# Hybrid attention layer: rotary rows turned as dense tiles, folded q and k, attention sums inverted over 128 partitions by way of DRAM, a new order at the start, no barrier ahead of the merge, post-norm read from PSUM

### Which function is being tuned?

```python
h = rmsnorm(x, pre_norm)
parts = split(h @ w_in)                      # w_in (1024, 11264)
# A: 3 groups of 8 heads of 64, dilation 1, 4, 16; rotary on the first 16 of 64 dims
for g in range(3):
    q, k = rope_partial(heads(parts[3*g])), rope_partial(heads(parts[3*g+1]))
    out_g, lse_g = banded attention along the dilated subsequence, |i-j| <= 64
out_a = sum_g softmax_g(lse_g) * out_g
# B: 8 heads of 64, each grid row of 64 tokens sees 8 rows x 16 columns, with a position bias
out_b = neighbourhood_attention(q, k, v, rpb)
# C: 4 heads of 128 into the 256 memory tokens
out_c = cross_attention(q, *split(rmsnorm(mem, mem_norm) @ w_mem_kv))
y = sum_b sigmoid(logits_b + bias_b) * ((out_b * silu(g_b)) @ w_branch_b)   # 3 branches
x = x + rmsnorm(y @ w_out, post_norm)
```

### What does the change do?

- Rotary: no permutation matmul. ScalarE evicts q and k blocks straight to their place, folded so that the tokens of one residue class are adjacent (scores then read q and k without strides). When all four blocks of a tensor are there, 6 DMAs gather its 2x16 rotary rows (and the swapped ones) into dense tiles of 128x512, VectorE does two multiplications and one addition on them, and 2 DMAs write them back. 24 such turns stand for 96. Projections run two pairs ahead of their attention (three q/k slots in place of two).
- Sums: one row per head is spread by DMA over 128 partitions (128x32 for A, 128x8 or 128x4 for B and C), inverted there, written to DRAM and read back broadcast. GpSimd multiplies. A deferred list (`later`, `tick`) places these steps some slots behind each other.
- The gates of A move from stage A into the last two pairs of stage B. The bias tables come masked from the host (NEG), and GpSimd's multiplications for them go.
- Start: other order of projections, weights admitted at other tiles, the rotary tables later, a Sqrt ahead of the loop.
- Merge: PSUM pairs used in turns of four, each step waits for its own banks only, the drained tail of B/C runs between merge steps. Weight slots are 8 in place of 10.
- End: squares and the scaled product are read from PSUM, without a copy to SBUF; 6 buffers of x in place of 3, 3 of out in place of 2.

```diff
-AORD = ((0, 1, 2), (2, 1, 0))
+AORD = ((0, 2, 1), (0, 2, 1))
-NW = 10
+NW = 8
+NXO = 6
+NON = 3
+NFIN = 3
+MPAIR = ((4, 5), (6, 7), (2, 3), (0, 1))
...
+    def later(self, slots, f):
+
+        self.waiting.append([slots, f])
+
+    def tick(self):
+        due = [w for w in self.waiting if w[0] <= 1]
+        self.waiting = [[s - 1, f] for s, f in self.waiting if s > 1]
+        for _, f in due:
+            f()
...
+    def rope_gather(w, which):
+
+        i = P.turn("rot", 2)
+        k = P.count("rot")
+        r = dict(w=w, which=which, slot=w % 3, i=i, k=k, use=(k + 1) // 2, aev=P.qk_ready[w, which, 3],
+                 g=subs[w][1], back=rot_of[i])
...
+        P.add("gather", j=r)
+        return r
+
+    def rope_chain(w, which, d1=2, d2=3):
+        def f():
+            r = rope_gather(w, which)
+            P.later(d1, lambda: P.add("rot", j=r))
+            P.later(d2, lambda: P.add("scatter", j=r))
+        return f
...
+    def a_final(hf, jj):
...
+        P.add("aden", j=r)
+        P.later(1, lambda: P.add("arec", j=r))
...
+        P.later(2, lambda: P.add("aback", j=r))
+        P.later(4, prods)
...
     for w in range(12):
...
+        dense = qk_groups(w + 2, 0) + vl + qk_groups(w + 2, 1)
...
+        P.later(1, lambda: P.add("fden", j=r))
+        P.later(2, lambda: (P.add("frec", j=r), P.add("fscr", j=r)))
+        P.later(3, lambda: P.add("fback", j=r))
+        P.later(4, prod)
...
+        if it in AFTER:
+            P.allow(AFTER[it], after=it)
+        if it == 15:
             P.allow(len(P.specs), after=15)
...
-            elif kind == "late":
-                l = a["j"]
-                pe.wait_ge(c_sem["perm"], 16)
-                pe.wait_ge(s_aev, max(l["fa"], l["rope"]["aev"]))
-                pe.wait_ge(s_dev, l["fd"])
-                e.matmul(bank(l["bank"]), lhsT=perm[:, :], rhs=qbs[l["rope"]["iq"]], start=True,
-                         stop=True).then_inc(s_dg, 1)
...
+                elif g == "qk":
...
+                        dst = dst.rearrange("p (r m) -> p m r", r=dil)[:, tb * nm:(tb + 1) * nm, :]
+                        o = o.rearrange("p (m r) -> p m r", r=dil)
+                    e.activation(out=dst, in_=o, func=AF.Copy).then_inc(s_aev, 1)
...
+            elif kind == "rot":
+                r = a["j"]
+                ti = {0: 0, 1: 1, 2: 2}[r["g"]]
+                dve.wait_ge(s_gat[r["i"]], 96 * r["use"])
...
+                for k in range(2):
+                    e.tensor_tensor(out=rt[k], in0=rots[r["i"]][k], in1=ropeT[ti][k], op=ALU.mult).then_inc(s_rm, 1)
+                dve.wait_ge(s_rm, 2 * r["k"])
+                e.tensor_tensor(out=rots[r["i"]][0], in0=rt[0], in1=rt[1], op=ALU.add).then_inc(s_rot, 1)
...
-            elif kind == "finrec":
-                q = a["j"]
-                tD = FT[q["j"]["i"]][0][:, q["o"]:q["o"] + 256]
-                dve.wait_ge(s_ae, q["j"]["ae"])
-                e.reciprocal(out=tD, in_=tD).then_inc(s_rec, 1)
+            elif kind == "frec":
+                r = a["j"]
+                c = cB[r["i"]][:, 0:8 if r["zkind"] == "B" else 4]
+                dve.wait_ge(s_fden[r["i"]], r["den_n"])
+                e.reciprocal(out=c, in_=c).then_inc(s_frec, 1)
...
+            elif kind == "gather":
+                r = a["j"]
+                src, i = qk[r["slot"]][r["which"]], r["i"]
+                R, Rs = rots[i]
+                sp.wait_ge(s_aev, r["aev"])
...
+                for h in range(2):
+                    o = 64 * h
+                    e.dma_start(out=R[o:o + 64, :], in_=src[o:o + 16, :]).then_inc(s_gat[i], 16)
+                    e.dma_start(out=Rs[o:o + 32, :], in_=src[o + 8:o + 16, :]).then_inc(s_gat[i], 16)
+                    e.dma_start(out=Rs[o + 32:o + 64, :], in_=src[o:o + 8, :]).then_inc(s_gat[i], 16)
+            elif kind == "scatter":
+                r = a["j"]
+                dst = qk[r["slot"]][r["which"]]
+                sp.wait_ge(s_rot, r["k"])
+                for h in range(2):
+                    o = 64 * h
+                    e.dma_start(out=dst[o:o + 16, :], in_=rots[r["i"]][0][o:o + 64, :]).then_inc(
+                        s_back[r["slot"]][r["which"]], 16)
...
+            elif kind == "fden":
+                r = a["j"]
+                i = r["i"]
+                sp.wait_ge(s_ae, r["ae"])
+                if r["zkind"] == "B":
+                    for h in range(2):
+                        e.dma_start(out=cB[i][64 * h:64 * h + 64, :], in_=dS[i][64 * h:64 * h + 1, :]).then_inc(s_fden[i], 16)
+                else:
+                    e.dma_start(out=cB[i][:, 0:4], in_=dS[i][0:1, :]).then_inc(s_fden[i], 16)
...
+                e.dma_start(out=scr_f[i:i + 1, 0:128 * n_].rearrange("o (p c) -> (o p) c", p=128),
+                            in_=cB[i][:, 0:n_]).then_inc(s_fscr[i], 16)
...
-                e.activation(out=osbs[i][:, nh * 512:(nh + 1) * 512], in_=bank(2 * (tt % 3) + nh),
-                             func=AF.Copy).then_inc(s_oc, 1)
...
+            e.activation(out=sqd[i], in_=o_bank(tt), func=AF.Square, accum_out=stat2[:, i:i + 1]).then_inc(s_ss, 1)
```

More of the change, by code:

```diff
@@ L119, in __init__ @@
         self.ring = {}
+        self.waiting = []
         self.specs = []
@@ L222, in sb @@
+    scr_f = nc.dram_tensor("scr_f", [NFIN, 1024], F32).ap()
     def sb(name, shape, dt):
[L223 to L231, removed]
+        return nc.sbuf_tensor(name, list(shape), dt).__enter__()
@@ L232, in build @@
+    hT = sb("hT", [128, 8, S], BF16)
+    za = sb("za", [128, 4, S], BF16)
+    ring = [sb("ring%d" % i, [128, 2048], BF16) for i in range(NW)]
+    accn = sb("accn", [128, 2, S], F32)
+    accd = sb("accd", [128, 2, S], F32)
     zc = accn[:, :, :].bitcast(BF16).rearrange("p j (a s) -> p (j a) s", a=2)
     zb = accd[:, :, :].bitcast(BF16).rearrange("p j (a s) -> p (j a) s", a=2)
-    memT = sb("memT", [128, 8, 256], BF16).__enter__()
-    ident = sb("ident", [128, 128], BF16).__enter__()
-    twos = sb("twos", [128, 128], BF16).__enter__()
@@ L237, in build @@
-    epsT = sb("epsT", [128, 1], F32).__enter__()
-    mb_sb = sb("mb_sb", [128, 24], F32).__enter__()
+    zs = (za, zb, zc)
+    memT = sb("memT", [128, 8, 256], BF16)
+    ident = sb("ident", [128, 128], BF16)
+    twos = sb("twos", [128, 128], BF16)
+    epsT = sb("epsT", [128, 1], F32)
+    mb_sb = sb("mb_sb", [128, 24], F32)
+    stat = sb("stat", [128, 4, 3], F32)
+    cA = sb("cA", [128, 32], F32)
+    cB = [sb("cB%d" % i, [128, 8], F32) for i in range(NFIN)]
+    pt = sb("pt", [128, NPB, 1024], BF16)
@@ L239, in build, with at @@
+    ps = [pt[:, i, :].rearrange("p (h x) -> p h x", h=2) for i in range(NPB)]
+    maskA = sb("maskA", [128, 2, 512], BF16)
+    kmT = sb("kmT", [128, 4, 256], BF16)
+    vm = sb("vm", [128, 2, 512], BF16)
     psall = nc.psum_tensor("psall", [128, 8 * 512], F32).__enter__()
+    arena = sb("arena", [128, 75264 // 2], BF16)
+    def at(off, size, dt):
+        v = arena[:, off // 2:(off + size) // 2]
+        return v if dt is BF16 else v.bitcast(dt)
     def bank(i):
         return psall[:, i * 512:(i + 1) * 512]
[L244 to L263, removed]
+    QK0 = (16384, 0, 8192)
+    qk = [[at(QK0[i] + 4096 * which, 4096, BF16) for which in range(2)] for i in range(3)]
+    vAs = [at(o, 8192, BF16).rearrange("p (t n) -> p t n", t=16) for o in (32768, 24576)]
@@ new lines, in build @@
+    ropeT = [[at(40960 + 2048 * (2 * g + k), 2048, F32) for k in range(2)] for g in range(3)]
+    rots = [[at(53248 + 1024 * (2 * i + k), 1024, BF16) for k in range(2)] for i in range(2)]
+    rt = [at(57344 + 2048 * k, 2048, F32) for k in range(2)]
+    ebr = [at(o, 5888, BF16).rearrange("p (h w q) -> p h w q", h=2, w=NE) for o in (40960, 52992)]
+    rps = [at(o, 3072, F32) for o in (46848, 49920)]
+    dS = [at(58880 + 4096 * i, 2048, F32) for i in range(NFIN)]
+    tN = [at(60928 + 4096 * i, 2048, F32) for i in range(NFIN)]
@@ L264, in build @@
+    gts = [at(71168 + 2048 * i, 2048, F32) for i in range(2)]
     qcs = [memT[:, 2 * i:2 * i + 2, :].rearrange("p c n -> p (c n)") for i in range(4)]
@@ L266, in build @@
     sqs = [za[:, i, :].bitcast(F32) for i in range(4)]
[L267 to L286, removed]
@@ L288, in build @@
-    zs = (za, zb, zc)
+    hbs = [pt[:, i, :] for i in range(4)]
+    gbc, gbm = qk[2][0].bitcast(F32), qk[2][1].bitcast(F32)
+    yT = at(0, 32768, BF16).rearrange("p (c s) -> p c s", c=8)
+    sgs = [at(32768 + 2048 * i, 2048, F32) for i in range(4)]
+    tts = [at(40960 + 2048 * i, 2048, F32) for i in range(4)]
+    uu = at(49152, 2048, F32)
+    wbs = [at(52992 + 4096 * i, 4096, BF16).rearrange("p (c n) -> p c n", c=4) for i in range(3)]
+    gpost = at(65280, 4096, F32)
+    hflat = hT[:, :, :].rearrange("p c s -> p (c s)")
@@ L327, in build @@
             for s, sn in ((2, "v"), (0, "q"), (1, "k")):
[L328 to L334, removed]
-    for hf in range(2):
[L336 to L342, removed]
```

(209 more changed lines are left out.)

832 lines of the change are left out of this document (306 added, 526 removed).

### What did one profiled run look like?

One profiled execution on the slowest core, in us unless ns is written; L12 is line 12 of the kernel. 1 busy time (PEld: TensorE's weight loads), 2 busy tenths in 40 slices (PEclk: granted clock), 3 DMA queues, 4 the chain that ended last, 5 costly groups with the idle time before them and its releaser, 6 DMA issues.

```text
span 1144.3 us, 18268 instructions; the slowest of 8 cores (1133.5 to 1144.3 us)
## 1 busy us (share of the span) xinstructions
PE 995.8 (87%) x6151; PEld 495.4 (43%) x6256; DVE 658.6 (58%) x821; ACT 508.7 (44%) x763; POOL 379.3 (33%) x334
## 2 busy tenths in 40 slices
PE   3579999999889998888879987877799999999995
PEld 2344555554455554643334433322244444444442
DVE  4376457668773778664758676777722222222366
ACT  4365654333346444434645654544332222222474
POOL 1045243345554434555331111111343434333200
PEclk9799999999999999988999998998999999999998
DMA  9697021120231404822201114100430407000287
GB/s 225 184 145 96 8 38 20 19 38 1 30 45 15 43 1 43 112 43 51 44 17 19 19 19 55 20 1 1 56 56 1 56 1 99 12 1 1 71 268 269
DMA packets 66073, 64.21 MB, mean 56 GB/s; under 512 B 2688, under 2 KB 59008, under 8 KB 65920
## 3 DMA queue, kind: packets, MB, share of 16 engines
q0 software_dynamic: 55200, 30.41, 21.6%
q1 hardware_dynamic: 10784, 32.64, 9.0%
HBM read 85.06 MB, written 8.39 MB: 82 GB/s over the span
## 4 chain that ended last, share of the span: by engine, by line
PE 64%; DVE 11%; DMA 9%; issue 8%; ACT 4%; POOL 2%; SPq 0%; DVEq 0%; ACTq 0%; POOLq 0%
PE psall L988 23%; PE psall L1086 15%; PE psall L1098 7%; PE psall L967 6%; PE psall L1008 3%; DMA xs<-x 3%; PE psall L1023 3%; PE psall L1049 3%; DMA ring<-w_in 2%; DMA rp<-rpbg 2%; DVE t L1341 2%; DVE tF L1320 1%; DVE pA L1328 1%; PE psall L1034 1%; PE psall L997 1%
## 5 line engine op out<-in xcount | busy, mean ns | idle before, releaser
L988 PE MATMUL psall<-hT,ring 128*128 128x512 bf16 x1463 | 362.4, 389 | 25.0 <-DMA ring<-w_in 11.3
L988 PEld LDWEIGHTS psall<-hT,ring 128*128 128x128 bf16 x1536 | 142.9, 99 | 199.1 <-issue 59.2
L1176 ACT ACTIVATE pA<-psall 128x1024 bf16<-128x1024 f32 (+3 forms) x176 | 167.6, 952 | 109.1 <-PE psall L1008 63.3
L1086 PE MATMUL psall<-hT,ring 128*128 128x512 bf16 x753 | 181.2, 381 | 4.5 <-DVE tF L1336 3.1
L1354 DVE TENSOR_TENSOR tt<-psall,sg 128x512 f32<-128x512 f32 x96 | 66.2, 691 | 179.8 <-PE psall L1098 171.2
L1212 ACT ACTIVATE sg<-psall,mb_sb 128x512 f32<-128x512 f32 x96 | 65.8, 687 | 176.1 <-PE psall L1086 176.1
L967 PE MATMUL psall<-ring,hT 128*128 128x256 bf16 x1024 | 133.4, 280 | 7.6 <-ACT vA L1144 4.9
L967 PEld LDWEIGHTS psall<-ring,hT 128*128 128x128 bf16 x1024 | 107.0, 116 | 36.9 <-issue 19.4
L1397 POOL TENSOR_TENSOR qT<-t,t 128x512 bf16<-128x512 f32 x48 | 65.6, 1367 | 170.8 <-DVE t L1298 167.4
L1279 DVE TENSOR_TENSOR t<-psall,multi 128x512 f32<-128x512 f32 x96 | 66.0, 688 | 90.9 <-ACT multi L1148 85.3
L1086 PEld LDWEIGHTS psall<-hT,ring 128*128 128x128 bf16 x768 | 75.2, 98 | 95.5 <-issue 5.8
(11 more groups left out here) (102 smaller groups left out, 1143.3 us busy)
## 6 DMA issues: line engine op xcount, KB each, us to landing
ring<-w_in POOLq DMA_DIRECT2D x44, 512.0 KB, 7.7
xs<-x SPq DMA_DIRECT2D x16, 512.0 KB, 6.0
out<-on SPq DMA_DIRECT2D x16, 512.0 KB, 3.7
accn<-x SPq DMA_DIRECT2D x8, 512.0 KB, 14.8
accd<-x SPq DMA_DIRECT2D x8, 512.0 KB, 14.4
rp<-rpbg SPq DMA_DIRECT2D x16, 224.0 KB, 2.5
ring<-w_mem POOLq DMA_DIRECT2D x4, 512.0 KB, 7.6
ring<-w_out POOLq DMA_DIRECT2D x4, 512.0 KB, 16.6
```

Of the source, the lines that this page charges most:

```text
L988: m = e.matmul(o, lhsT=wv[:, c, col:col + 128], rhs=hT[:, c, j["tb"] * 512:(j["tb"] + 1) * 512], start=(c == 0), stop=(c == 7))
L1086: m = e.matmul(bank(b), lhsT=wv[:, c, a["nc4"] % 2 * 128:a["nc4"] % 2 * 128 + 128], rhs=hT[:, c, sl], start=(c == 0), stop=(c == 7))
L1176: e.activation(out=ps[j["ip"]][:, :, lo:hi], in_=sv[:, :, lo:hi], func=AF.Exp, scale=sc_c if kind == "scoreC" else 0.125).then_inc(s_exp, 1)
```

### How fast was the old version?

| what | value |
|---|---|
| time, median of 3 runs | 1147.5 us (lowest 1142.69) |
| profiled execution | 1145.31 us, span of its slowest core 1144.3 us |
| spans of the cores | 1133.5 to 1144.3 us, mean granted clock 0.965 to 0.971 |
| busy: TensorE / VectorE / ScalarE / GpSimd | 995.8 / 658.6 / 508.7 / 379.3 us |
| chain of waits | TensorE 64%, VectorE 11%, DMA 9%, issue 8%, ScalarE 4% |
| DMA | 64.21 MB in 66073 packets; weights (software queue) 30.41 MB |

### Faster or slower?

The edit cost 2.3% of the run time.

The changed kernel takes 1170.59 us (median of 4 runs, lowest 1169.03) where the kernel before takes 1146.89 us (median of 4 runs, lowest 1142.69). One run of each fell in a slower state of the chip, which both medians include; the ratio, over the fast runs alone, is 1.0227, 95% interval 1.0204 to 1.0251.

A forecast was written before the change was run, and what follows sets the result against it. The prediction took TensorE to bound the kernel (995.8 us busy of 1144.3). Its terms, 22 + 18 + 30 + 10 + 10 - 8 = 82 us gained, gave 1065 us, range 1030 to 1105.

The forecast's parts named there:

- a cost of 8 us for the DMA round trips, to VectorE: In-order VectorE waits for landings before small reciprocals and rotary turns, and one behind a weight load delays masks: 8 us back.
- The prediction's way to the other side: Small DMAs queue behind weight loads, VectorE stands still, TensorE starves, its clock falls: 180 us lost, 90 gained; slower 0.05.
- The 30 us for the reciprocals of stage B/C: Stage B/C: 109.4 us of reciprocals go and gates of A fill the last pairs, cutting TensorE's waits: 30 us gained.
- The 22 us for the permutation matmuls: Rotary: 96 permutation matmuls taken off TensorE, priced at 0.25 us each like projections: about 22 us gained.
- 18 us for the start: Start: rotary products leave VectorE and q/k of two pairs give TensorE work early: 18 us gained.
- 10 us for stage A: Stage A: TensorE's waits for evictions and VectorE give 10 us.
- The 10 us for barrier and end: Missing barrier and a shorter end, where TensorE was busy 10.19 of the last 24 us: 10 us gained.

### Why was the prediction wrong?

The prediction was 1065 us, a gain of 82 us; the measured change is a loss of 24 us (1170.6 against 1146.9).

**The main cause.** SyncE issues the loads of the position bias and the DMAs of the round trips of the sums (to 128 partitions, to DRAM and back) from one in-order queue. Each step of a round trip waits for another engine or for a landing (over the kernel, 62.1 us for the small reciprocals and 55.7 us for their results to land in DRAM), so SyncE reaches a bias load only when ScalarE already stands at it: 90.4 us of ScalarE's waits in stage B/C (12 waits, 12.3 us at most), which become 85.6 us of TensorE's waits for exps. Two independent edits show it. With each bias load placed one piece earlier and all round trips kept, the kernel took 1081.4 us. With the loads left in place and the round trips of B/C taken away, it took 1091.6 us. They take back 89 and 79 us of the 1170.6, so the loss needs both: loads issued at the last moment, and round trips in front of them.

**The clock multiplied it.** Around one such stall, from the trace of the changed kernel:

```profile
560.00:567.00 7.00, 6.86 (x38) 2.38 (x36) 3.57 (x6) 5.29 (x8) 0.00 (x0) 1.00 0.03 3
567.00:577.00 10.00, 2.97 (x18) 1.12 (x18) 1.12 (x3) 2.34 (x4) 1.99 (x2) 0.78 0.42 89
577.00:582.00 5.00, 5.00 (x20) 1.77 (x19) 2.02 (x4) 1.26 (x3) 0.54 (x1) 0.50 0.00 0
582.00:590.00 8.00, 8.00 (x47) 3.92 (x46) 1.59 (x3) 4.52 (x7) 0.00 (x0) 0.95 0.01 1
```

TensorE was idle for 7 of 10 us, and the next 5 us ran at a granted clock of 0.50, that is 1.2 GHz in place of 2.4. The whole stage had 0.87 in the changed kernel and 0.97 with the loads early. It became 80.7 us shorter by that edit (362.0 to 281.3 us): 63.4 us are idle time of TensorE, and 17.3 us are busy time of the same matmuls, which went with the higher clock. The Trainium skill, "TensorE: Matmul & The Clock Gate", section "What's actually happening", says that the clock passes only a part of its pulses by default and that activity of the array releases it; the trace agrees (0.50 from 577 to 582 us, behind the idle stretch, and 0.95 from 582 to 590 us, behind unbroken work).

**The step that failed: a cost of 8 us for the DMA round trips, to VectorE.** The prediction asked who waits for the small DMAs and named VectorE; it did not ask what else shares the queue that issues them. VectorE's waits for the gathered sums are 17.4 us in all, and they grew to 32.5 us in the run with early bias loads, which is 89 us faster. Its longer waits, for the rotary gathers (73.4 us), stayed in the run with both faults mended (71.1 us at 1069.1 us), so they are not the loss either. What the round trips cost in place of 8 us is the 79 to 89 us of the late bias loads. The prediction's way to the other side (1235 us, chance of a slower kernel 0.05), VectorE standing still at landings behind weight loads, had the falling clock right and the engine wrong: the loads whose issue was late were those of the bias, and ScalarE stood still.

**Put at nothing: the folded evictions.** The diff writes q and k of the dilated groups with a stride, and the sum has no term for it. 64 of ScalarE's 128 evictions take 2.4 to 2.9 us where they took 597 ns, 117 us more on ScalarE. The scores that read without strides save TensorE some 17 us (38.7 us against 56.2 in three shapes). The balance is a loss: on top of early bias loads, evictions in token order took the time from 1081.4 to 1069.1 us. On the changed kernel as it is, they gave 3 us by the medians and about 10 us by the ratios to the kernel before. The Trainium skill, "SBUF — State Buffer", section "Door 1: The DMA port swizzle", says that SBUF works in lines of 16 bytes and that each access which crosses to a new line pays. The folded writes put 2-byte elements 256 or 1024 bytes apart, so the factor of 4 here agrees with its direction; no run tried smaller strides.

**The 30 us for the reciprocals of stage B/C: near in size, wrong in cause.** To compare the stages, the work that moved between them has to be taken off: the 128 matmuls of the gates of A came into stage B/C and 64 projections of B's q and k went out of it, 64 more in all, worth some 16 us. With both faults mended (bias loads one piece earlier, q and k evicted in token order), the stage takes 278.8 us with these 16 us added, against 298.5 before, so some 36 us were gained. But with the full-width reciprocals put back it takes 281.1 us, and the whole kernel 1071.5 against 1069.1 us. The gain is therefore not that of the smaller reciprocals. What remains as its source is the rest of the new stage: gates of A as filler in the last pairs, no barrier and the drained tail behind it. Which of these pays how much was not measured apart.

**The 22 us for the permutation matmuls, 18 us for the start and 10 us for stage A: 34 for 50.** In the kernel with both faults mended, stage A ends at 473.2 us against 523.6, 50 us earlier, and 16 of these are the work that moved. Of the 34 left, the permutations can be 22 to 24 (an estimate: 96 matmuls at 0.25 us; no run puts them back alone). That leaves 10 to 12 us for start and stage A together, where 28 were forecast. At the start, the first score of A comes 14 us later in the changed kernel (105.8 for 91.8) with 17.7 us more TensorE work done by then. TensorE's waits for normalised tiles fell only from 30.3 to 21.5 us, and weights still cost 11 us.

**The 10 us for barrier and end: right in size.** Merge and end take 313.1 us against 322.2, and 314.7 us with both faults mended. No run tells the barrier from the end.

With both faults mended the kernel takes 1069.1 us, 101.5 us less than the changed kernel, so the two faults are nearly the whole of the miss of 105.6 us. That 1069.1 lies so close to the 1065 forecast is in part luck: too little came at the start and in stage A, more than forecast in stage B/C, and there from another source than the reciprocals.

### What carries over to other kernels?

Before work is moved to DMAs, list for the queue that will issue them every other load in it, and ask how far ahead of its reader each is issued once the new waits stand in front; a load that cost little where it stood (here 9.7 us of ScalarE's waits in stage B/C before, 90.4 us after) becomes late. Place such loads at least one use ahead, or take the chain that waits out of their queue; both worked here, while issuing the loads from another engine's queue was not tried. Where a diff changes an access pattern only, price the instruction anew: an eviction that takes four times as long looks the same in the code's structure. And before two stages are compared, count what moved into each and what moved out.

### What did the runs show of the hardware?

- An eviction of 128x512 from PSUM to bf16 in SBUF takes ScalarE 597 ns with contiguous writes, and 2.4 to 2.9 us when consecutive elements land 256 or 1024 bytes apart.
- Score matmuls with q and k read at strides cost 56.2 us in all, 38.7 us without; 64x128 tiles took 420 ns strided and 218 contiguous, 64x256 tiles 322 and 287 on average. With early bias loads in both kernels (clock of stage A 0.96 and 0.97), the median over all shapes is 253 ns contiguous and 392 ns strided.
- A row of 512 sums spread over 64 partitions by DMA (2 KB) lands in 1.9 us, and the way back, broadcast to 64 partitions (128 KB), takes 3.0 us. With the bias loads early, sums inverted by this trip or in full width made no measurable difference to the kernel's time (1069.1 and 1071.5 us).
